# Conformer convolution: another engine issues the returns of the first pass's normed rows

### What is the reference?

```python
def conv_mixer(h, w_in, b_in, dw_w, dw_b, ln_g, ln_b, w_out, b_out):
    a, g = jnp.split(h @ w_in + b_in, 2, axis=-1)
    y = a * jax.nn.sigmoid(g)
    y = lax.conv_general_dilated(              # depthwise, 31 taps, causal
        y, dw_w[:, None, :].astype(y.dtype), (1,), [(CONV_K - 1, 0)],
        dimension_numbers=("NWC", "WIO", "NWC"),
        feature_group_count=CONV_WIDTH) + dw_b
    y = jax.nn.silu(layer_norm(y, ln_g, ln_b))
    return y @ w_out + b_out
```

### Which lines change?

GpSimd takes the `h_back` steps of pass 0 (32 transfers); SyncE keeps those of pass 1 (16). The transfers, their waits and their place in the list of steps are the same.

```diff
@@ gpsimd
                         e.tensor_tensor(out=acc2[p], in0=acc2[p], in1=squares[:, k:k + 2, :],
                                         op=ALU.add).then_inc(S["acc"], 1)
+                elif kind == "h_back" and a[0] == 0:
+                    p, cc, k, over = a
+                    if cc == H_GROUPS[k][0]:
+                        e.wait_ge(*sem(over))
+                        e.wait_ge(S["h_out%d_%d" % (p, k)], 16 * len(H_GROUPS[k]))
+                    rows = hsc_d[p][cc].rearrange("g (c s) u -> (g c) s u", s=4)
+                    for ti in ((0, 1) if p == 0 else (2,)):
+                        e.dma_start(out=phases(hb[:, cc, ts_[ti]], 1),
+                                    in_=rows[:, :, 88 * (ti % 2):88 * (ti % 2) + 88]).then_inc(S["hb%d" % p], 16)
                 elif kind == "co_extra":
@@ sync
-                elif kind == "h_back":
+                elif kind == "h_back" and a[0] == 1:
                     p, cc, k, over = a
```

### Where does the old version spend its time?

How to read it: one execution, slowest core, us unless ns; L and a number is a source line. 1 busy time by engine, 2 the same in 40 slices (tenths; PEclk the granted TensorE clock), 3 DMA queues, 4 the chain that set the end, 5 groups by cost and what they waited for, 6 DMA issues and landing times.

```text
span 4818.8 us, 100969 instructions; the slowest of 8 cores (4798.8 to 4818.8 us)
## 1 busy us (share of the span) xinstructions
PE 4435.0 (92%) x34404; PEld 3288.6 (68%) x34404; DVE 3026.4 (63%) x5482; ACT 1059.3 (22%) x2285; POOL 1170.9 (24%) x1354
## 2 busy tenths in 40 slices
PE   0499999998999999999999999999897699999998
PEld 0266877774455777887767877776675467877775
DVE  7447777774455677778747877785425334555556
ACT  1410111115314211111141111113435431110112
POOL 0100321224003312322242222224643231211220
PEclk9899999999999999999999999999998899999999
DMA  9688888886385678888749888885758635444443
GB/s 292 153 177 169 174 178 178 184 172 138 63 200 124 136 172 182 184 175 180 172 95 191 181 179 178 179 179 120 151 96 145 132 65 86 80 80 80 80 81 107
DMA packets 438224, 709.30 MB, mean 147 GB/s; under 512 B 86752, under 2 KB 128608, under 8 KB 437344
## 3 DMA queue, kind: packets, MB, share of 16 engines
q0 software_dynamic: 171424, 335.66, 43.6%
q1 hardware_dynamic: 266304, 367.18, 26.7%
HBM read 1006.66 MB, written 31.72 MB: 215 GB/s over the span
## 4 chain that ended last, share of the span: by engine, by line
PE 83%; DMA 5%; DVE 4%; issue 3%; ACT 2%; SPq 2%; POOL 1%; DVEq 0%; ACTq 0%; POOLq 0%
PE bank L1309 39%; PE bank L1375 27%; PE bank L1326 12%; PE bank L1471 2%; DVE SB L1647 2%; PE bank L1413 2%; DMA SB<-wstream 1%; PE bank L1445 1%; DMA SB<-xT 1%; PE bank L1385 1%; POOL SB L1927 1%; SPq L2049 1%; DMA SB<-adaw 1%; ACT SB L1501 1%; DMA SB<-gws 1%
## 5 line engine op out<-in xcount | busy, mean ns | idle before, releaser
L1309 PE MATMUL bank<-SB 128*128 128x264 bf16 x16912 | 1915.2, 276 | 9.8 <-DVE SB L1739 6.2
L1309 PEld LDWEIGHTS bank<-SB 128*128 128x128 bf16 x16912 | 1653.7, 98 | 261.3 <-issue 10.9
L1375 PE MATMUL bank<-SB 128*128 128x352 bf16 x9216 | 1425.3, 314 | 29.6 <-DMA SB<-wstream 12.6
L1375 PEld LDWEIGHTS bank<-SB 128*128 128x128 bf16 x9216 | 899.2, 98 | 509.1 <-issue 38.1
L1781 DVE SCALAR_TENSOR_TENSOR SB<-bank,SB 128x352 f32<-128x352 f32 x1248 | 723.0, 582 | 409.8 <-PE bank L1375 398.6
L1647 DVE SCALAR_TENSOR_TENSOR SB<-SB 128x512 f32<-128x512 f32 x1080 | 846.1, 783 | 46.4 <-DMA SB<-adaw 28.2
L1326 PE MATMUL bank<-SB 128*128 128x352 bf16 x4704 | 728.8, 317 | 28.4 <-ACT SB L1501 11.5
L1326 PEld LDWEIGHTS bank<-SB 128*128 128x128 bf16 x4704 | 463.8, 99 | 277.9 <-issue 30.6
L1918 POOL DMA_DIRECT2D SB<-wstream x324 | 252.8, 781 | 1620.0 <-PE bank L1375 1019.4
L1940 POOL TENSOR_TENSOR SB<-SB 128x264 bf16<-128x264 f32 x302 | 296.3, 981 | 1326.1 <-ACT SB L1533 1326.1
L1739 DVE TENSOR_TENSOR SB<-SB 128x1024 bf16<-128x1024 bf16 x604 | 407.5, 694 | 60.1 <-PE bank L1309 56.3
(11 more groups left out here) (94 smaller groups left out, 2156.0 us busy)
## 6 DMA issues: line engine op xcount, KB each, us to landing
SB<-wstream POOLq DMA_DIRECT2D x295, 1024.0 KB, 10.7
SB<-adaw SPq DMA_DIRECT2D x1152, 256.0 KB, 5.1
SB<-wstream POOLq DMA_DIRECT2D x32, 768.0 KB, 9.2
xspill<-SB SPq DMA_DIRECT2D x20, 704.0 KB, 5.2
SB<-xspill SPq DMA_DIRECT2D x20, 704.0 KB, 8.0
SB<-xT SPq DMA_DIRECT2D x3, 2816.0 KB, 26.0
outT<-SB SPq DMA_DIRECT2D x12, 704.0 KB, 3.3
SB<-hphase SPq DMA_DIRECT2D x48, 88.0 KB, 3.2
```

The lines of the kernel that those rows point to most:

```text
L1309: ins = e.matmul(bank[z[0]][:, 0:TQ], lhsT=weights[:, kc, :], rhs=moving[:, kc, :], start=(opens and kc == 0), stop=(kc == 7), skip_group_ ...
L1375: ins = e.matmul(bank[y[0]][:, 0:TN], lhsT=pc[:, j * 512 + dcl * 128:j * 512 + dcl * 128 + 128], rhs=AB[:, chunks[j], ts_[ti]], start=(j = ...
```

### How long did it take before?

| | |
|---|---|
| time, median of 3 runs | 4828.01 us (4816.65 to 5423.78) |
| profiled execution, its own time | 4820.34 us |
| its span, slowest core (all: 4798.8 to 4818.8) | 4818.8 us |
| TensorE matmul busy | 4435.0 us (92%) |
| VectorE busy | 3026.4 us (63%) |
| ScalarE busy | 1059.3 us (22%) |
| GpSimd busy | 1170.9 us (24%) |
| DMA issues of `h_back`, all 48, on SyncE | 88.0 KB each, median 3.2 us to landing |

### Faster or slower?

About level: a run takes 0.19% less time than it did.

The changed kernel takes 4815.69 us, median of 12 runs (4807.55 to 4823.26). Against the kernel before the ratio is 0.9981, 95% interval 0.9972 to 0.999: about 9 us less (0.0019 × 4820), between 5 and 13 us. The profiled execution took 4821.08 us, on a slowest core of 4819.5 us. In some executions, of either kernel, the cores of one die run slower at a lower granted clock; ratios are taken from executions without this, and where a profiled one had it the cores of the other die are used. A single execution says little of so small a difference: the cores' spans differ by up to 39 us in it, and the stage in question starts between 3650 and 3685 us of the span. So the stretch of the change is compared by an interval inside each core, averaged over the 8 cores.

A forecast was written before the change was run, and what follows sets the result against it. TensorE, 92% busy, was taken to set the pace behind the mixer but to starve around the change. From the profiled 4820 us, minus 11 + 5 = 16 gives 4804; from the timed median 4806 us; range 4792 to 4828 us.

The forecast's parts named there:

- TensorE waits there for rows from DRAM: Last convolutions of the second pass wait 47.6 us for rows returning late, because SyncE issues first-pass returns ahead of them.
- GpSimd has room for 32 issues: Around the change GpSimd was busy 18.46 of 80 us; 32 issues at 0.78 us add some 25 us.
- the gain is not given back later: Behind the mixer TensorE, 92% busy over the whole kernel, sets the pace, so the gain should stay.
- The late statistics: Second pass's statistics come no sooner than about 15 us after the last normed rows land, cutting but not reversing the gain.
- the 16 us: Output product (L1471) starts sooner by 11 + 5 = 16 us once SyncE is relieved of first-pass returns.
- the 10.83 us of issues ahead of the longest wait: First group of first-pass returns on SyncE, ahead of the 23.2 us TensorE wait: 10.83 us, counted in full as 11.
- the 11.0 us behind it: Two later groups of first-pass returns on SyncE, 6.00 and 5.00 us, counted by half as 5 us.
- the second term: The 5 us in 11 + 5, from SyncE's return issues behind the longest wait, 11.0 us counted by half.
- 4804 us: Whole-kernel sum: the profiled 4820 us minus 16 us.
- 4806 us: Whole-kernel forecast from the timed median, called a little higher than the 4804 us sum.

### Why the prediction missed: the direction held, the size did not

**The main cause.** The change makes the kernel 0.19% faster because SyncE no longer issues the first pass's returns ahead of the last stores and returns of the convolution's rows. The output product starts 10.3 us sooner (93.5 us instead of 103.8 us after the first of the last seven convolutions, mean of 8 cores), and the rest of the kernel takes 1038 us in both. That it is the issues, and not the weight blocks that the change delays by up to 28 us, was shown from two sides. With two weight blocks held back in both kernels until the last convolution was done, moving the returns still brought 9.9 us (82.5 us instead of 92.3 us). With four weight blocks put ahead of the returns on GpSimd, two at their old times, one some 9 us later and one some 6 us sooner than before, the output product still started 12.1 us sooner than before. Two further kernels agree, though each changes more than SyncE's order. With 20 returns left on SyncE but put behind its last return of the convolution's rows, the last convolution started at 86.2 us instead of 101.2 us; their bytes left the stretch with them. With only the last 12 of the 32 returns put back on SyncE, the output product started at 102.5 us; a weight block was issued some 19 us sooner there than in the changed kernel, among those 12.

**What held.** The prediction said that TensorE waits there for rows from DRAM because SyncE is busy issuing, that GpSimd has room for 32 issues, and that the gain is not given back later. GpSimd's issues took 0.75 us each, 24 us, near the 25 us predicted. The late statistics that the prediction feared did not come: TensorE waited 1.1 us for GpSimd's sums behind the first 16 products in the changed kernel, and 1.6 us in the kernel before (the core shown of each).

**The step that failed** is the last one of the sum: the 16 us by which SyncE was to be free sooner were passed on in full to the output product. The prediction took the flights of the transfers, from issue to landing, as they were: their lengthening was a term put at nothing. SyncE's last store of the convolution's rows is indeed issued 16.5 us sooner (75.1 us instead of 91.6 us). From there to the end of issuing the last return of these rows took 8.6 us instead of 6.8 us, and from there to the last convolution 7.2 us instead of 2.8 us. 16.5 − 1.8 − 4.4 = 10.3 us. About 6 us were lost between the store's issue and the last convolution.

**The 16 us itself** came out near the 16.5 us partly by luck. The prediction counted the 10.83 us of issues ahead of the longest wait in full and the 11.0 us behind it by half. The fifth convolution came 13.0 us sooner, and then had to wait for VectorE, so only 3.5 us of the 16.5 us were left for the second term. The 10.83 us were not a fixed price of eight issues either. They were measured with a weight block issued 0.2 us ahead; with the block held back the same eight took 5.1 to 5.8 us on the eight cores, where they had taken 9.6 to 13.2 us. Nor do the two terms simply add: with the last 12 returns put back, the fifth convolution kept its 13 us and the output product came only 1.3 us sooner than before. Those 12 issues stretched from 11.0 to 21.5 us on the core shown, beside two weight blocks, so how much of the loss is SyncE's order and how much the blocks stays open.

**A slip in the total.** The prediction's 4804 us is 16 us below the profiled 4820 us. Its 4806 us is called the same sum from the timed median, but that median is 4828.01 us, and 16 us less is 4812 us. Against the median 4806 us forecasts 22 us, 6 us more than the terms give. Measured were 4815.69 us, and 9 us by the ratio.

**Where the missing 6 us went.** The last stretch has much the same bytes to carry in less time, 7.79 MB in 42 us before and 7.17 MB in 34 us after. The view of the DMA queues from 3736 to 3778 us in the kernel before (core 4; first line: busy tenths of the DMA engines in 40 slices; then transfers, KB each and median us from issue to landing):

```profile
DMA  9999636889899999145769979999306788999012
SB<-xspill SPq DMA_DIRECT2D x6, 704.0 KB, 6.4
SB<-yphase SPq DMA_DIRECT2D x3, 88.0 KB, 6.1
```

The same from 3744.6 to 3778.4 us after (core 6):

```profile
DMA  9999999999999998899999998999799999899930
SB<-xspill SPq DMA_DIRECT2D x4, 704.0 KB, 11.0
SB<-wstream POOLq DMA_DIRECT2D x2, 1024.0 KB, 10.6
SB<-yphase SPq DMA_DIRECT2D x2, 88.0 KB, 11.8
```

Before, there were gaps; after, there are hardly any, and a return of the convolution's rows took 11.8 us to land instead of 6.1 us. What was in there beside the rows was tried. With two weight blocks (2 MB) held until the last convolution was done, the output product came another 11.0 us sooner in the changed kernel and 11.5 us sooner in the kernel before. With six reloads (4.2 MB, and their waits) put behind the last return of the convolution's rows, the last convolution came 18.0 us sooner, but the output product only 4.3 us, since the returns on GpSimd then set its start. So two chains meet at the output product, and the change shortened one until it ended near the other.

The larger part of the 6 us, the 4.4 us behind the last issue, comes from the weight block that GpSimd issues at the end of the returns. In the changed kernel it goes out within about 1 us of the last return of the convolution's rows. On the five cores where it went first, the last convolution started 8.0 to 9.9 us after the end of the return's issue; on the three where the return went first, 3.0 to 4.7 us, and on all cores of the kernel before 1.9 to 3.7 us. With the two blocks held back this time was 3.7 us in the mean, and with the blocks put ahead of the returns 3.0 us. In both kernels the stretch from the last store to the end of that issue did not get shorter (10.7 and 10.5 us, against 8.6 us). With the six reloads taken out of it, it took 3.8 us, and the time behind it rose to 11.2 us, with a weight block up to 4.4 us ahead and the reloads right behind. Whether the reloads fill that stretch by their bytes or by their waits was not separated.

The Trainium skill, page "DMA: Bandwidth & Descriptors", section "Issuing engines are not separate DMA queues", says that transfers started from different engines interleave on the same 16 DMA engines, and that issuing from several engines saves the time of the issuing sequencer alone. The runs agree: the DMA engines' time on the two queues is 70.3% of the span before (26.7% and 43.6%) and after (25.7% and 44.6%), and of SyncE's saved time 16.5 us showed at the last store and 10.3 us came through.

**The range** of 4792 to 4828 us held the 4815.69 us. It reached from no gain to one of 36 us against the median before, so it says little of the working behind it.

### What carries over to other kernels?

When issues are moved to another engine, what the freed engine issues sooner is only the first half of the sum: what lands depends on what else is in flight. Look at the busy tenths of the DMA engines in that stretch; where they are mostly at 8 or 9, as here, ask first which large transfer nobody needs yet (here two 1 MB weight blocks, worth 11 us, as much as the move of the engine). Also ask which wait of the same queue comes next: an advance that ends at a second block of issues can be lost again; here freeing SyncE of 20 of the 32 returns brought 1.3 us, though a weight block had moved beside the rest. And where a move puts new instructions ahead of others on the receiving engine, read when those others are now issued: here a weight block came to stand beside the last return, and where it went out first the wait behind that return was 8 to 10 us instead of 3 to 5 us. A measured issue time, too, belongs to what was in flight when it was measured: eight returns took SyncE about 11 us with a weight block beside them and about 5 us without.

### What did the runs show of the hardware?

- The time that SyncE needs to issue a transfer rises with what else is in flight. The 32 returns of 88 KB took it 0.63 us each in the median, 0.52 us at least. Eight in a row took 10.83 us in the kernel before, with a 1 MB weight block issued 0.2 us ahead, and 5.25 us with that block held back (the core shown of each). With 20 of the 32 returns moved to GpSimd, the next eight took 16.93 us with one such block issued 2.2 us ahead and one 1.1 us after their start. In the changed kernel one return of the convolution's rows took 6.71 us to issue, 3.6 us after a weight block.
- GpSimd's issues of the same transfers stayed at 0.75 us each. Instead there were pauses of 3 to 8 us between them, ended by nothing that the profile shows ("issue"). They are not due to the two weight blocks alone, as a pause of 6.56 us stood among the last returns also with both blocks held back (core 1); what ends them stays open. From the changed kernel with the weight blocks put ahead of the returns (core 5):

```profile
3741.92 1.49 POOL L1988 DMA_DIRECT2D SB<-hphase  x2 [7.92 <-issue]
3748.36 0.75 POOL L1988 DMA_DIRECT2D SB<-hphase  x1 [4.96 <-issue]
3754.59 0.75 POOL L1988 DMA_DIRECT2D SB<-hphase  x1 [5.48 <-issue]
```

- The same 32 transfers show as 16384 fewer packets under 512 B on the page (86752 before, 70368 after, that is 512 for each), and as 1536 more packets in GpSimd's queue (48 for each). The DMA engines' time did not fall with them: SyncE's queue went from 26.7% to 25.7% of the span, GpSimd's from 43.6% to 44.6%.
- From issue to landing the returns took a median of 3.3 us on SyncE in the kernel before and 4.8 us on GpSimd after.
